# Up block double-buffered, high halves of the weights first, and gate's low-half matmuls behind the preceding tile's seventh product

**Profile.** The page is one execution under the profiler, slowest core; times in us unless marked ns, Lnnn a source line. Parts: engine busy times, 40 slices in busy tenths (PEclk is TensorE's granted clock), DMA queues, the critical chain, the costliest instruction groups (busy, mean ns, idle before and its releaser), DMA issues.

```text
span 2004.5 us, 37487 instructions
## 1 busy us (share of the span) xinstructions
PE 1901.5 (95%) x15280; PEld 1869.6 (93%) x15280; DVE 1321.0 (66%) x1889; ACT 900.8 (45%) x1271; POOL 197.8 (10%) x247
## 2 busy tenths in 40 slices
PE   7999999999989999999889999999998999999997
PEld 7999999999988999999889999999998899999996
DVE  6444434568777577577787577577777875766775
ACT  5222312455555354355465354354545553544543
POOL 1000000130200000001110000013202000000012
PEclk9999999999999999999989999999999999999998
DMA  5222222322244344353144344362223443444431
GB/s 203 85 103 86 86 92 95 107 83 74 95 116 134 109 127 148 95 147 133 63 121 136 107 127 147 97 180 95 77 93 94 126 136 98 136 127 116 137 127 46
DMA packets 63690, 225.83 MB, mean 113 GB/s; under 512 B 7152, under 2 KB 9488, under 8 KB 63552
## 3 DMA queue, kind: packets, MB, share of 16 engines
q1 hardware_dynamic: 52576, 184.87, 25.8%
q0 software_dynamic: 10976, 38.98, 10.7%
HBM read 221.52 MB, written 2.31 MB: 112 GB/s over the span
## 4 chain that ended last, share of the span: by engine, by line
PE 61%; DVE 12%; DMA 10%; issue 9%; ACT 7%; POOL 0%; SPq 0%; DVEq 0%; ACTq 0%; POOLq 0%
PE main L598 31%; PE main L739 10%; PE main L634 8%; DMA raw<-weights_dram 6%; DMA w_lo<-weights_dram 4%; PE aux L739 3%; PE aux L634 2%; PE aux L889 2%; DVE w_lo L1373 2%; ACT w_lo L1027 2%; ACT w_hi L985 2%; DVE tau L1470 1%; DVE tau L1476 1%; DVE x L1625 1%; ACT wx L1044 1%
## 5 line engine op out<-in xcount | busy, mean ns | idle before, releaser
L598 PE MATMUL main<-part_hi,w_hi 128*128 128x260 f32 x1888 | 383.2, 284 | 6.4 <-DVE tmp L1390 3.0
L598 PE MATMUL main<-part_hi,w_lo 128*128 128x260 f32 x1888 | 380.6, 283 | 0.0
L598 PE MATMUL main<-part_lo,w_hi 128*128 128x260 f32 x1888 | 379.9, 283 | 0.0
L1373 DVE TENSOR_TENSOR w_lo<-raw,w_hi 128x1024 fp32r<-128x1024 f32 (+1 forms) x203 | 258.0, 1273 | 92.5 <-ACT w_hi L985 88.9
L598 PEld LDWEIGHTS main<-part_hi,w_hi 128*128 128x128 f32 x1888 | 292.2, 189 | 9.0 <-issue 6.6
L634 PE MATMUL main<-part_hi,w_hi 128*128 128x260 f32 x792 | 234.0, 295 | 63.3 <-DMA w_lo<-weights_dram 53.2
L598 PEld LDWEIGHTS main<-part_hi,w_lo 128*128 128x128 f32 x1888 | 291.2, 189 | 0.0
L598 PEld LDWEIGHTS main<-part_lo,w_hi 128*128 128x128 f32 x1888 | 290.7, 189 | 0.0
L985 ACT ACTIVATE w_hi<-raw 128x1024 fp32r<-128x1024 f32 (+1 forms) x212 | 217.6, 1032 | 151.4 <-PE main L739 84.7
L634 PE MATMUL main<-part_lo,w_hi 128*128 128x260 f32 x792 | 228.1, 288 | 0.0
L634 PE MATMUL main<-part_hi,w_lo 128*128 128x260 f32 x792 | 227.8, 288 | 0.0
(11 more groups left out here) (253 smaller groups left out, 3647.8 us busy)
## 6 DMA issues: line engine op xcount, KB each, us to landing
raw<-weights_dram SPq DMA_DIRECT2D x344, 512.0 KB, 3.3
w_lo<-weights_dram POOLq DMA_DIRECT2D x66, 512.0 KB, 5.7
x<-x_in_dram SPq DMA_DIRECT2D x4, 520.0 KB, 7.3
y_out<-x SPq DMA_DIRECT2D x8, 260.0 KB, 2.6
mix<-p_in_dram POOLq DMA_DIRECT2D x2, 520.0 KB, 3.9
tau<-ln_dram POOLq DMA_DIRECT2D x2, 512.0 KB, 3.9
tau<-ws_dram POOLq DMA_DIRECT2D x2, 512.0 KB, 5.2
bs<-bs_dram POOLq DMA_DIRECT2D x2, 256.0 KB, 4.1
```

Source lines behind the costliest of these rows:

```text
L598: last = pe.matmul(ps[:, q, 0:HALF], ww[:, s, w], xx[:, k, q * HALF:(q + 1) * HALF], start=(a == 0 and b == 0), stop=(a == kts - 1 and b = ...
L1373: dve.tensor_tensor(w_lo[:, s, 0:c], raw[:, s, 0:c], w_hi[:, s, 0:c], ALU.subtract).then_inc(wlo, 1)
```

**Old kernel.**

| what | before |
| --- | --- |
| median of 3 runs | 2014.01 us (2008.53 to 2018.9) |
| profiled execution, its own time | 2006.28 us |
| its span | 2004.5 us |
| PE busy | 1901.5 us, 95% |
| PEld busy | 1869.6 us, 93% |
| DVE busy | 1321.0 us, 66% |
| ACT busy | 900.8 us, 45% |
| POOL busy | 197.8 us, 10% |
| mean DMA rate | 113 GB/s |
| granted TensorE clock, mean | 0.987 |

**Computes.**

```python
def swiglu(x, wg, wu, wd):
    return (jax.nn.silu(x @ wg) * (x @ wu)) @ wd

x = x + 0.5 * swiglu(rms_norm(x, n_ffn1[i]), w_ffn1_gate[i], w_ffn1_up[i], w_ffn1_down[i])
x = x + mix                      # spatial gate and RG-LRU heads
x = x + 0.5 * swiglu(rms_norm(x, n_ffn2[i]), w_ffn2_gate[i], w_ffn2_up[i], w_ffn2_down[i])
x = x + sigmoid(rms_norm(x, n_ple[i]) @ w_ple_gate[i]) * (p[i] @ w_ple_proj[i])
```

**Modification.**

`wx` becomes two pairs, one for even and one for odd tiles. The odd pair lies over two of the buffers of the norm's squares, whose sum gets a buffer of its own. ScalarE and VectorE cut the second half of up for the next tile instead of the current one. Each product runs its eight matmuls with the high weights first and its four with the low weights last; the wait for the low weights stands between them for P1, P6, P7 and P3. From the third tile of a chunk, P1's high matmuls are issued before the preceding tile's P7 and its low ones after it. The first two tiles' products are reordered, and so are the calls on ScalarE and VectorE; the first down block uses the common `lo` and its count. The table of product counts (`products`) follows the new order and is left out here.

```diff
         xr, at = region(at, 2, XRW)
         praw, _ = region(at, 2, TOK)
         vt, at = region(at, NCH + 1, WA)
-        rs = sb("rs", [P, 3, TOK])
-        rs_sum = rs[:, 2, :]
+        with nc.sbuf_tensor("rs", [P, 2, TOK], F32) as rs:
+            pass
+        with nc.sbuf_tensor("wx_odd", [P, 2, HB], F32R) as wx_odd:
+            pass
+        sb("rs_home", [P, 2, TOK])
+        rs_sum = sb("rs_sum", [P, TOK])[:, :]
 
         def sq(n):
             return rs[:, n % 2, :]
...
         def T(k):
             return tmp[:, k, :] if k < 4 else tmp45[:, k - 4, :]
 
-        wx_hi, wx_lo = wx[:, 0, :], wx[:, 1, :]
+
+        def wx_part(t, lo):
+            return (wx_odd if t % 2 else wx)[:, lo, :]
+
         tau12, tau34 = tau[:, 0:2 * HB], tau[:, 2 * HB:4 * HB]
         A1, A2 = slice(0, HALF), slice(HALF, TOK)
 
...
@@ -624,15 +630,31 @@
                                      start=True, stop=True)
                 last.then_inc(st1, 1)
 
-            def product(ps, hi_w, lo_w, hi_x, lo_x, start, stop, k_wait=None):
+            def product_high(ps, hi_w, hi_x, lo_x):
+
+                for k in range(KH):
+                    for b, xx in enumerate((hi_x, lo_x)):
+                        pe.matmul(ps, hi_w[:, k * P:(k + 1) * P], xx(k), start=(k == 0 and b == 0),
+                                  stop=False, skip_group_check=True)
+
+            def product(ps, hi_w, lo_w, hi_x, lo_x, start, stop, k_wait=None, low=None):
 
                 for k in range(KH):
                     if k_wait is not None:
                         k_wait(k)
                     w = slice(k * P, (k + 1) * P)
-                    for b, (ww, xx) in enumerate(((hi_w, hi_x), (hi_w, lo_x), (lo_w, hi_x))):
-                        last = pe.matmul(ps, ww[:, w], xx(k), start=(start and k == 0 and b == 0),
-                                         stop=(stop and k == KH - 1 and b == 2), skip_group_check=True)
+                    for b, xx in enumerate((hi_x, lo_x)):
+                        pe.matmul(ps, hi_w[:, w], xx(k), start=(start and k == 0 and b == 0),
+                                  stop=False, skip_group_check=True)
+                return product_low(ps, lo_w, hi_x, stop, low)
+
+            def product_low(ps, lo_w, hi_x, stop, low):
+
+                if low is not None:
+                    pe.wait_ge(*low)
+                for k in range(KH):
+                    last = pe.matmul(ps, lo_w[:, k * P:(k + 1) * P], hi_x(k), start=False,
+                                     stop=(stop and k == KH - 1), skip_group_check=True)
                 return last
 
             def seven_ffn(l, which, u0, g0):
...
@@ -669,20 +691,30 @@
                         else:
                             pe.wait_ge(c21_ev, S + t - 1)
                         pe.wait_ge(gate_hi, S + t + 1)
-                        pe.wait_ge(gate_lo[gate_slot(t)], 16 * ((S + t) // 2 + 1))
                         kw = (lambda k: pe.wait_ge(xlo, XT * stat + 2 * k + 1)) if first and t == 0 else None
-                        product(X(G, t), *gate_w(t, 0), *a11, True, False, kw).then_inc(prod, 1)
+                        product(X(G, t), *gate_w(t, 0), *a11, True, False, kw,
+                                (gate_lo[gate_slot(t)], 16 * ((S + t) // 2 + 1))).then_inc(prod, 1)
+
+                    def P1_high(t):
+                        pe.wait_ge(c21_ev, S + t - 1)
+                        pe.wait_ge(gate_hi, S + t + 1)
+                        product_high(X(G, t), gate_w(t, 0)[0], *a11)
+
+                    def P1_low(t):
+                        product_low(X(G, t), gate_w(t, 0)[1], a11[0], False,
+                                    (gate_lo[gate_slot(t)], 16 * ((S + t) // 2 + 1))).then_inc(prod, 1)
 
                     def P2(t):
                         kw = (lambda k: pe.wait_ge(xlo, XT * stat + 2 * k + 2)) if first and t == 0 else None
                         product(Y(G, t), *gate_w(t, 1), *a12, True, True, kw).then_inc(prod, 1)
 
                     def P6(t):
-                        pe.wait_ge(lo12_s, S + t + 1)
+                        pe.wait_ge(whi, n + 2 * t + 2)
                         pe.wait_ge(p1_copy, S + t + 1)
                         if first and t == 0:
                             pe.wait_ge(sx_lo, 2 * KH * (S // HT0 + 1))
-                        product(X(G, t), *slot_w(3, 1), *s2, False, False).then_inc(prod, 1)
+                        product(X(G, t), *slot_w(3, 1), *s2, False, False,
+                                low=(lo12_s, S + t + 1)).then_inc(prod, 1)
 
                     def P5(t):
                         if t >= 2:
@@ -691,33 +723,36 @@
 
                     def P7(t):
                         pe.wait_ge(u2_copy, S + t + 1)
-                        pe.wait_ge(lo34_s, S + t + 1)
-                        product(X(G, t), *slot_w(2, 0), *s3, False, False).then_inc(prod, 1)
+                        pe.wait_ge(hi34_s, S + t + 1)
+                        product(X(G, t), *slot_w(2, 0), *s3, False, False,
+                                low=(lo34_s, S + t + 1)).then_inc(prod, 1)
 
                     def P4(t):
                         pe.wait_ge(c22_ev, S + t + 1)
                         product(X(G, t), *slot_w(2, 1), *a22, False, True).then_inc(prod, 1)
 
                     def P3(t):
-                        pe.wait_ge(wlo, n + 2 * t + 2)
-                        product(Z(G, t), wx_hi, wx_lo, *s4, False, True).then_inc(unit, 2)
+                        pe.wait_ge(hib_s, S + t + 1)
+                        product(Z(G, t), wx_part(t, 0), wx_part(t, 1), *s4, False, True,
+                                low=(wlo, n + 2 * t + 2)).then_inc(unit, 2)
 
                     P1(0)
+                    P2(0)
                     P1(1)
-                    P2(0)
...
                     if first:
                         stat1(stat)
+                    P7(0)
                     P2(1)
-                    P6(0)
-                    P5(0)
-                    P7(0)
                     P4(0)
                     P6(1)
                     P5(1)
                     P3(0)
                     for g in range(1, tiles - 1):
-                        P1(g + 1)
+                        P1_high(g + 1)
                         P7(g)
+                        P1_low(g + 1)
                         P2(g + 1)
                         P4(g)
                         P6(g + 1)
...
@@ -742,7 +777,7 @@
                         return last
 
                     P7(last_t)
-                    pe.wait_ge(dlo_s, 3 * (S // HT0) + c + 1)
+                    weights_in(d)
                     if first:
                         pe.wait_ge(std_s, stat + 1)
                     down_part(0, 0, 2, True)
...
@@ -1038,10 +1073,10 @@
                 act.wait_ge(wlo, n + 1)
                 act.activation(w_hi[:, 2, :], tau34, ACT.Copy).then_inc(hi34_s, 1)
 
-            def hi_b(n, T_):
+            def hi_b(n, t):
 
                 act.wait_ge(raw_in[(n + 1) % SLOTS], 16 * ((n + 1) // SLOTS + 1))
-                act.activation(wx_hi, raw_up(n, 1), ACT.Copy).then_inc(hib_s, 1)
+                act.activation(wx_part(t, 0), raw_up(n, 1), ACT.Copy).then_inc(hib_s, 1)
 
             def seven_ahead(j, n, T_):
 
...
@@ -1128,25 +1163,23 @@
                         act.wait_ge(hf_s, h + t + 1)
                         act.activation(hparts(l)[0][:, t, :], T(2 + t % 2), ACT.Copy).then_inc(hhi, 1)
 
+                    act.wait_ge(unit, n)
+                    hi12(n, S)
                     if first:
-                        copy_p1(0)
-                        copy_p1(1)
-                        act.wait_ge(unit, n)
-                        hi12(n, S)
                         sigma_hi(stat, KH - 1)
-                        root(stat)
                         act.wait_ge(sx_lo, 2 * KH * (S // HT0 + 1))
-                        hi_b(n, S)
-                    else:
-                        act.wait_ge(unit, n)
-                        hi12(n, S)
-                        hi_b(n, S)
-                        copy_p1(0)
-                        copy_p1(1)
+                    hi_b(n, 0)
+                    copy_p1(0)
+                    copy_p1(1)
                     gate(2)
                     copy_u2(0)
                     copy_p5(0)
+                    if first:
+                        root(stat)
                     hi12(n + 2, S + 1)
+                    if first:
+                        act.wait_ge(ssum_s, SUMS * (stat + 1))
+                    hi_b(n + 2, 1)
                     done(0, "P4")
                     hi34(n + 2, S + 1)
                     silu(0)
...
@@ -1167,10 +1200,8 @@
                         if g + 2 < tiles:
                             hi12(n + 2 * g + 4, S + g + 2)
                     t = tiles - 1
-                    act.wait_ge(unit, n + 2 * t)
-                    hi_b(n + 2 * t, S + t)
+                    gate(t + 2)
                     h_hi(t - 1)
-                    gate(t + 2)
                     silu(t)
```

(67 more changed lines are left out.)

**Effect.** The kernel now needs 3.3% less time.

The changed kernel takes 1947.2 us (median of 4 runs, 1946.97 to 1950.45) against 2014.39 us before (4 runs): a ratio of 0.9672, 95% interval 0.9645 to 0.9699, or 67 us. The profiled executions, the source of every row, took 2006.28 us before and 1950.45 us after, 55.8 us apart.

A forecast was written before the change was run, and what follows sets the result against it. The prediction took TensorE's 62.8 us of waits, caused by a loop through raw longer than a tile's work, as the cap; less 21 us that stay, 42 us go: 2014 - 42 = 1972 us, between 1953 and 1998.

The forecast's parts named there:

- A loop through raw: Gate-and-up tiles: load, sums, up's cut and remainder free raw; one turn of 12.52 us exceeds 10.2 us of matmuls.
- the 62.8 us: TensorE's waits in nine stretches of tiles: 53.2 us for gate's low half, 9.6 us for the fourth product's addition.
- Three links: Up's split a tile ahead, gate's negation before up's cut, and the low half needed later together remove the waits.
- the tile-ahead cut: Up's split moves one tile ahead into a second buffer, freeing raw about a tile sooner; sums no longer wait.
- gate's negation first: On ScalarE, gate's negation comes before up's 0.62 us cut.
- the low half asked for later: TensorE needs gate's low half 20 matmuls (2.4 us) later, so the 7 to 8 us accumulating transfer fits.
- 42 go and 21 stay: Of TensorE's 62.8 us of waits, 21 stay (about 13 in openings, some 8 for DVE), giving a 42 us gain.
- the 8 us set aside for DVE's turn: Some 8 us of waits left in the forecast because DVE, near 9 us a tile, barely fits.
- the openings: Opening tile of each of three FFNs: low half late by up to 5.3 us; about 13 us of waits stay.
- the cap: TensorE's waits where the change acts, 62.8 us in all, limit the gain to about 3%.

**Why the prediction was wrong.**

The main cause of the outcome is the place of up's cut. With the second buffer and up's second half cut one tile ahead, and all other orders of the steady tiles and of the opening as before (a chunk's last tile and the first down block's count stayed as changed), the kernel took 1952.25 us against 2012.81 us, 61 of the 67 us. Before, up's cut of a tile stood behind the sums of the tile after it, and their load could start only when the cut one tile earlier had freed `raw`. So one turn of load, sums, cut and remainder had to fit into each tile; in the second chunk of the first FFN with the seven products three turns took 11.7 us in the mean where the matmuls need 10.1 us. Cut a tile ahead, the same turn spans two tiles, and in the second chunk TensorE is busy for all of the 82.12 us that eight tiles take. ScalarE's half of this, in the steady tiles of the full change:

```diff
                         act.wait_ge(unit, n + 2 * g)
-                        hi_b(n + 2 * g, S + g)
                         gate(g + 2)
+                        hi_b(n + 2 * g + 2, g + 1)
```

Here `hi_b` is the cut of up's second half, for tile `g` before and `g + 1` after, and `gate` is gate's negation and cut.

- *A loop through raw, longer than the work, sets the tile.* Right: breaking the loop alone gave 61 us, and putting TensorE's products alone in the new form, with the loop left as it was, took 2014.71 us against 2013.72 us. But not every tile waited, as was said: the 62.8 us are 42 waits in 66 tiles.
- *Three links give the gain: the tile-ahead cut, gate's negation first, the low half asked for later.* Only the first does. With the products put back to the old form the kernel took 1947.18 us, and with the old orders on ScalarE and VectorE as well 1946.11 us, as against 1947.2 us. Asking later was worth nothing either with the loop or without it. Gate's negation first, alone in the kernel before, took 1992.53 us against 2013.72 us, a gain that the tile-ahead cut leaves no room for.
- *Of 62.8 us of waits, 42 go and 21 stay.* TensorE's waits in the products fell from 63.0 to 20.6 us, by 42.4 us. That the sum came out is luck, as its split was off: of the 8 us set aside for DVE's turn 1.8 us stayed, and the openings keep 18.8 us, not 13, because the wait for the low half gave way to waits for the first product's copy (8.6 us) and for the activations' low parts (7.2 us).
- *The waits are the cap, about 3%, so 42 us is the gain.* This is the step that failed: the price of the waits was taken as their idle time alone, read from one execution. The gain was 67.2 us, beyond the cap, and the time of 1947.2 us lies below the range of 1953 to 1998 us. To the 42.4 us of waits come 1.1 us of other idle time, 12.3 us of TensorE's busy time and 11.4 us between the profiled and the timed executions.

What the idle time left out shows in the second chunk, 90.10 us before and 82.12 us after. Of the 8.0 us, 4.9 us were idle. The starts of the matmuls before show the rest (start us, us, from TensorE's timeline):

```profile
743.98 0.28 PE L634 MATMUL aux<-part_hi,wx 128*128 128x260 f32 x1
746.71 0.36 PE L634 MATMUL main<-part_hi,w_hi 128*128 128x260 f32 x1 [2.45 <-DMA w_lo<-weights_dram]
746.90 0.28 PE L634 MATMUL main<-part_lo,w_hi 128*128 128x260 f32 x1
...
747.52 0.42 PE L634 MATMUL main<-part_hi,w_lo 128*128 128x260 f32 x1
747.74 0.42 PE L634 MATMUL main<-part_hi,w_hi 128*128 128x260 f32 x1
```

A matmul is recorded with 0.28 us but in a full stretch the next one starts 0.12 us behind it, so 0.16 us of each gap count as busy. The Trainium skill's page "Perfetto Trace Analysis", section "Summary: the profiler window per engine type", says that the end of a TensorE instruction in the profile is an estimate; the 0.28 us against a spacing of 0.12 us fit that. The first matmul behind a gap then holds TensorE for 0.19 us (0.22 us behind other gaps). And behind this wait of 2.4 us the granted clock was 0.50, the lower level of 1.2 GHz, from 747.19 to 750.60 us: matmuls started 0.22 us apart, and 1.5 us were lost while TensorE counted as busy. The other 1.6 us are the gaps' hidden parts, the matmuls behind them and spacings a little over 0.12 us.

Over the whole span TensorE's busy time shrank by 12.3 us for the same matmuls. Counted from the starts of the matmuls in the two traces, 9.7 us of this lie at the gaps, 69 before and 30 after: 6.3 us that the recorded ends hid, and 3.4 us in the first matmul behind a gap. The clock gave nothing back: its mean over the span was 0.987 before and 0.986 after. The stretches at 0.50 add up to 54.5 us before and 55.5 us after; what the steady tiles were rid of came back in the openings and elsewhere. In the opening of the first of these FFNs it was 3.41 us before and 6.83 us after (window and its us; busy us of PE, PEld, DVE, ACT and POOL, instructions in brackets; granted clock, DMA share, GB/s; before first):

```profile
556.04:559.45 3.41, 3.02 (x14) 3.06 (x15) 1.38 (x2) 0.05 (x1) 0.00 (x0) 0.50 0.05 18
```

```profile
560.70:567.53 6.83, 6.08 (x26) 6.01 (x27) 3.53 (x6) 3.60 (x7) 0.88 (x1) 0.50 0.65 139
```

What the other 2.6 us of busy time are was not traced.

The last 67.2 - 55.8 = 11.4 us lie between the profiled and the timed executions: the kernel before was profiled at 2006.28 us, 8.1 us under its median and below each of its timed runs, and the changed one at 1950.45 us, 3.3 us above its median. The sum took its waits from an execution faster than the usual one, and set the gain against the median. Why the kernel before spreads more (2008.53 to 2018.9 us) was not tried; the mean granted clock does not settle it, as it was 0.987 in a run of 2017.02 us and 0.982 in one of 2010.24 us.

**What to carry to other kernels.**

When an engine waits in tile after tile, look first for a turn that is longer than the tile's work, and for the buffer whose release closes it. Here moving that release one tile ahead was worth 61 us and the later request nothing, and where the turn stood, the time of one wait that was removed came back at the next. Move a wait's needed time only when the transfer itself is late. And price a recurring wait above its idle time: here each gap also cost a quarter of a microsecond that was recorded as busy. Set a gain that is read from one execution against that execution's own time, not against the median.

**What the runs showed of the hardware.**

- Transfers of 512 KB issued close together slow each other. In the kernel before, the 26 loads of up issued 0.6 us behind the accumulating transfer landed 6.3 to 7.8 us after issue, and those transfers 6.7 to 8.2 us after theirs. With ScalarE's two calls swapped, so that the load came 2.07 us behind, 39 such loads took 4.6 to 6.2 us and the transfers 5.2 to 5.9 us. In both kernels gate's next load followed up's by 1.2 us.
- A single wait of 2.4 us in a busy stretch of the kernel before was followed by 3.41 us at a granted clock of 0.50, with matmuls 0.22 us apart. In the kernel before with its products alone in the new form, five waits of 6.4 us in all, the longest 2.3 us, left the clock at 1.00 over the same stretch, 90.36 us (second chunk of the first FFN with the seven products).
- A gap cost TensorE more than the profile shows as idle: 0.16 us of it lie inside the recorded 0.28 us of the matmul ahead of it, and the first matmul behind it held TensorE for 0.19 to 0.22 us in place of 0.12 us.
